# A two-layer hybrid decoder step: the scans of both recurrent mixers moved into projections, and filler matmuls of the norm gaps removed

**Profiler page.** The page is one execution under the profiler, slowest core; times in us unless marked ns, Lnnn a source line. Parts: engine busy times, 40 slices in busy tenths (PEclk is TensorE's granted clock), DMA queues, the critical chain, the costliest instruction groups (busy, mean ns, idle before and its releaser), DMA issues.

```text
span 2244.2 us, 27574 instructions
## 1 busy us (share of the span) xinstructions
PE 2058.1 (92%) x10563; PEld 1666.2 (74%) x10563; DVE 1434.9 (64%) x1638; ACT 1132.6 (50%) x1177; POOL 148.3 (7%) x179
## 2 busy tenths in 40 slices
PE   7887689989999998879889999999999999999995
PEld 6775576646999898646548788888888888888884
DVE  5417823343555654564335888888888888888884
ACT  4132122223444455103123877777777777777773
POOL 2001301010000000330010100000000000000000
PEclk9997789989999998679999999999999999999998
DMA  6331435464687353246553999999999999999992
GB/s 157 106 95 57 145 100 207 168 234 131 226 281 235 112 166 117 84 116 238 186 202 132 370 361 383 373 369 378 370 381 361 386 355 391 366 381 364 395 364 76
DMA packets 184174, 556.60 MB, mean 248 GB/s; under 512 B 12606, under 2 KB 15898, under 8 KB 183686
## 3 DMA queue, kind: packets, MB, share of 16 engines
q1 hardware_dynamic: 165326, 475.96, 58.7%
q0 software_dynamic: 17472, 74.82, 10.2%
q10 hardware_dynamic: 1296, 4.72, 0.5%
HBM read 533.76 MB, written 34.90 MB: 253 GB/s over the span
## 4 chain that ended last, share of the span: by engine, by line
PE 80%; DVE 12%; DMA 3%; ACT 3%; issue 2%; POOL 0%; POOLq 0%; DVEq 0%; ACTq 0%; SPq 0%
PE banks L1330 28%; PE banks L1321 14%; PE banks L740 7%; PE banks L772 6%; PE banks L773 5%; PE banks L774 5%; PE banks L792 4%; PE banks L1109 2%; DMA arena<-in_cache_mem_k 1%; PE banks L822 1%; PE banks L1342 1%; DVE arena L1953 1%; DMA arena<-in_xa_wq 1%; DVE arena L2023 1%; DVE arena L2164 1%
## 5 line engine op out<-in xcount | busy, mean ns | idle before, releaser
L2248 DVE TENSOR_TENSOR expert_parts<-arena,expert_parts 128x2048 fp32r<-128x2048 f32 x224 | 509.2, 2289 | 65.7 <-ACT expert_parts L1666 65.6
L1666 ACT ACTIVATE expert_parts<-arena 128x2048 fp32r<-128x2048 f32 x224 | 428.6, 1917 | 110.0 <-PE banks L1330 89.3
L1330 PE MATMUL banks<-expert_parts,token_parts 128*128 128x512 f32 x1920 | 459.5, 397 | 3.6 <-DVE token_parts L2251 3.6
L1330 PEld LDWEIGHTS banks<-expert_parts,token_parts 128*128 128x128 f32 x1920 | 360.1, 188 | 90.7 <-issue 3.8
L772 PE MATMUL banks<-token_parts,weight_parts 128*128 128x264 f32 x960 | 281.3, 293 | 31.6 <-DVE weight_parts L1723 11.2
L2248 DVE TENSOR_TENSOR weight_parts<-arena,weight_parts 128x2048 fp32r<-128x2048 f32 x112 | 255.8, 2290 | 60.0 <-ACT weight_parts L1666 60.0
L773 PE MATMUL banks<-token_parts,weight_parts 128*128 128x264 f32 x960 | 278.6, 290 | 0.0
L774 PE MATMUL banks<-token_parts,weight_parts 128*128 128x264 f32 x960 | 278.3, 290 | 0.0
L1723 DVE TENSOR_TENSOR weight_parts<-arena,weight_parts 128x1024 fp32r<-128x1024 f32 (+1 forms) x146 | 171.6, 1193 | 139.9 <-ACT weight_parts L1370 126.4
L1666 ACT ACTIVATE weight_parts<-arena 128x2048 fp32r<-128x2048 f32 x112 | 215.0, 1921 | 60.7 <-PE banks L1321 37.8
L1370 ACT ACTIVATE weight_parts<-arena 128x1024 fp32r<-128x1024 f32 (+1 forms) x146 | 150.1, 1035 | 186.0 <-PE banks L774 156.9
(11 more groups left out here) (429 smaller groups left out, 2306.5 us busy)
## 6 DMA issues: line engine op xcount, KB each, us to landing
arena<-in_moe_w_gate SPq DMA_DIRECT2D x112, 1024.0 KB, 7.7
arena<-in_moe_w_up SPq DMA_DIRECT2D x112, 1024.0 KB, 7.3
arena<-in_moe_w_down SPq DMA_DIRECT2D x112, 1024.0 KB, 7.3
arena<-in_ev_w_in SPq DMA_DIRECT2D x36, 512.0 KB, 3.7
arena<-in_cache_mem_k POOLq DMA_DIRECT2D x16, 1024.0 KB, 6.7
arena<-in_cache_mem_v POOLq DMA_DIRECT2D x16, 1024.0 KB, 6.0
arena<-in_od_w_in SPq DMA_DIRECT2D x32, 512.0 KB, 3.8
token_rows<-in_x_prompt POOLq DMA_DIRECT2D x25, 512.0 KB, 5.3
```

The lines of the kernel that those rows point to most:

```text
L1330: last = mm(ps[:, 2 * (kind == "up") + half, :], x, w[:, k * width + half * SL:k * width + (half + 1) * SL], start=(c == 0 and w is hi and ...
L1666: f(parts_of(u)[0], raw_of(u), ACT.Copy).then_inc(S("hi_made"), 1)
L2248: TT(lo, raw_of(u), hi.bitcast(F32), ALU.subtract).then_inc(S("lo_made"), 1)
```

**Timings so far.**

| | before |
|---|---|
| three runs, us | 2240.7, 2239.31, 2233.41 (median 2239.31) |
| profiled execution, us | 2245.91 |
| its span, us | 2244.2 |
| PE busy | 2058.1 us, 92% |
| PEld busy | 1666.2 us, 74% |
| DVE busy | 1434.9 us, 64% |
| ACT busy | 1132.6 us, 50% |
| POOL busy | 148.3 us, 7% |
| mean granted TensorE clock | 0.946 |

**Task.**

```python
def mixer_even(h, conv0, ssm0, ...):
    u, v, z, xbc, dt = split(h @ w_in)
    u = gelu(u)
    v = layernorm(gelu(v))
    ya = u * (tril(ws) @ v + bs)                  # 8 groups, chunks of 128 tokens
    xbc = silu(causal_dwconv(xbc, conv0))
    xs, bm, cm = split(xbc)
    dtf = softplus(dt + dt_bias)
    y, ssm_new = ssd_scan(xs, dtf, a, bm, cm, ssm0)  # 16 heads, state 64 x 128 each
    yb = group_rmsnorm((y + d_skip * xs) * silu(z))  # 2 groups
    return concat(ya, yb) @ w_out

def mixer_odd(h, s0, lb, ...):
    q, f, i, g = split(h @ w_in)
    fg = lb + (1 - lb) * sigmoid(f)
    q, k, logf = silu(q), 1 - fg, log(fg)
    o, s_new = gla_chunked(q, k, i, logf, s0)     # 8 heads, state 128 x 128 each, chunks of 64
    return group_rmsnorm(o) * silu(g) @ w_out     # one group to a head
```

**Change tried.** The results of the program stay the same; its orders, some buffers and some engines change.

- **Even mixer, order.** z is projected before v. Then come, in this order, the turns of dt and the sample scales, the transposes of x (now emptied by VectorE), of B, the sample rows, the products of C and B, the decay matmuls, the conv tails, and the first two cumulative sums. ScalarE does the conv's SiLUs before it empties z, and the softplus step of dt after four tiles of z.
- **Scan inside v.** `beside_v` issues the steps of the scan at points of v's projection. The scan's tiles use banks 4 and 6 with semaphores of their own (`take_side`). v is first copied raw, its Gelu comes after the scan.
- **u.** The mean of v is now summed inside u, the squares later in it, and the spreads of six samples stand at other points. VectorE takes the samples in another order: 0, 1, centring of v, 2, 3, root and scaling, 4, masks of the gate weights, 5, the gating, 6, 7, then the product with z.
- **State decays.** GpSimd's two multiplications go; ScalarE does each as 8 instructions of 128 columns with a scale for every partition (`decay_s0`, `decay_h`).
- **Gate bias.** The bias is split into a high and a low float32r row, and two one-row matmuls of 256 columns take the place of two float32 ones of 128 for a tile.
- **out0** starts when the first gated chunk is there (`half_ready`), and the group squares are summed at the 8th point (was the 5th).
- **Odd mixer.** fg, logarithm, cumulative scan, exponentials and their products go by chunk of channels. Transposes, attention and updates stand inside g (`beside_g`, 32 points, banks 4 to 7). Heads and their square sums alternate; VectorE does all head norms before the sample loop; six state buffers in place of four, of which two are loaded early.
- **Norm gaps.** `stay_busy` and its calls go.

```diff
-            return ps[:, n % 4, :]
+            return ps[:, (n - first["logit"] + 1) % 4, :]
...
+        weights("z", w0[:, 2048:3072])
         weights("v", w0[:, 1024:2048])
-        weights("z", w0[:, 2048:3072])
...
-                    g.tensor_tensor(s0[b % 4], s0[b % 4], exc[:, :, b:b + 1].broadcast_to([P, DC, P]), ALU.mult) \
-                        .then_inc(S("s0_decayed"), 1)
...
+            pool.wait_ge(S("y_ssd_done"), 8)
+            load_s0(2), load_s0(3)
+            pool.wait_ge(S("side_emptied"), TURNS + 2)
             g.dma_start(o["ssm_prompt"][0, 0].rearrange("g h p n -> (g h p) n").rearrange("(c p) n -> p c n", p=P),
...
+            for b in range(1, NB + 1):
+                pool.wait_ge(S("s0_used"), b)
+                g.dma_start(ssm_out[b - 1].rearrange("(c p) n -> p c n", p=P), s0[(b - 1) % 4]) \
+                    .then_inc(S(f"state_stored{(b - 1) % 2}"), 16)
+                if 4 <= b + 2 < NB:
+                    load_s0(b + 2)
...
+                    pool.wait_ge(S("side_done"), later_done(ATT + 1))
+                    load_h(0), load_h(1)
...
-                    load_h(0), load_h(1), load_h(2), load_h(3)
-                    for b in range(NB + 1):
-                        if b < NB:
-                            pool.wait_ge(S(f"state_loaded{b % 4}"), 32 + 16 * (b // 4 + 1))
-                            g.tensor_tensor(st[b % 4], st[b % 4], es[:, :, b:b + 1].broadcast_to([P, DC, P]), ALU.mult) \
-                                .then_inc(S("h0_decayed"), 1)
...
+                    pool.wait_ge(tile_done, n_of("ho7") + 1)
+                    load_h(2), load_h(3), load_h(4)
+                    pool.wait_ge(S("hgrn_stored"), 16)
+                    load_h(5)
...
-            def stay_busy():
-
-                for c in range(DC):
-                    mm(ps[:, 6, 0:2 * P], ones, at(PERS + 8384, 2 * P), start=(c == 0), stop=(c == DC - 1))
...
-            stay_busy()
...
-            project("v", HT, DC, D)
...
+            project("z", HT, DC, D)
+
+            pe.wait_ge(S("mixer_by_scalar"), SAMPLE_SCALES)
...
-            project("z", HT, DC, D)
...
+                b = take_side(n_csb(i))
...
+            v_steps = [0]
+
+            def beside_v():
+
+
+                i = v_steps[0]
+                v_steps[0] += 1
+                if i in (1, 3, 5, 7):
+                    ssd(i // 2)
+                    csb(i // 2 + 2)
+                if i in (8, 9):
+                    states(i - 8)
+                if i == 10:
+                    pe.wait_ge(S("side_emptied"), STATES + 2)
+                    ssd(4)
+                    csb(6)
+                if i == 12:
+                    ssd(5)
+                    csb(7)
+                if i == 13:
+                    ssd(6)
+                if i == 15:
+                    ssd(7)
+                    for half in range(2):
+                        b = take_side(TURNS + half)
+                        for c in range(4):
+                            last = tr(b[:, c * P:(c + 1) * P], sfin[:, (4 * half + c) * P:(4 * half + c + 1) * P], ident)
+                        last.then_inc(S("side_done"), 1)
+
...
+            csb(0), csb(1)
+            project("v", HT, DC, D, beside_v)
...
-                if i % 2 == 0 and i // 2 < 6:
-                    spread_bc(i // 2)
-                if i == 8:
+                if i in (0, 1, 4, 7, 11, 14):
+                    spread_bc((0, 1, 4, 7, 11, 14).index(i))
+                if i == 3:
                     pe.wait_ge(S("y_ssd_used"), 8)
+                    pe.wait_ge(S("v_gelu"), DC)
+                    for c in range(DC):
+                        last = mm(ps[:, 7, 0:T], ones, V[:, c, :], start=(c == 0), stop=(c == DC - 1))
+                    last.then_inc(S("mixer_sums"), 1)
+                if i == 9:
...
+                if i == 9:
...
+            pe.wait_ge(S("mixer_by_vector"), BIAS_LO)
             for h in range(8):
                 b = take(n_of("mixA", h))
+                for part in (bs_hi, bs_lo):
+                    mm(split(b[:, 0:TP], 2), onehot_r[32:33, 0, :],
+                       part[:, h * P:(h + 1) * P].unsqueeze(1).broadcast_to([1, 2, P]), start=(part is bs_hi), stop=False)
                 for j in range(2):
-                    mm(b[:, j * P:(j + 1) * P], v_tm[:, j, h * P:(h + 1) * P], wsT[:, h, :], start=True, stop=False)
-                    last = mm(b[:, j * P:(j + 1) * P], ones[32:33, :], bsr[:, h * P:(h + 1) * P], start=False, stop=True)
+                    last = mm(b[:, j * P:(j + 1) * P], v_tm[:, j, h * P:(h + 1) * P], wsT[:, h, :], start=False, stop=(j == 1))
...
+            def half_ready(c):
+
+
+                if c < DC:
+                    pe.wait_ge(S("ya_ready"), c + 1)
+                else:
+                    pe.wait_ge(S("yb_ready"), c - DC + 1)
...
-                if out_steps[0] == 5:
+                if out_steps[0] == 8:
...
+            project("out0", UZ, 16, D, beside_out, half_ready)
...
-                stay_busy()
                 if l == 0:
                     square_sums(k_pre + 2)
-                    stay_busy()
...
+            def beside_g():
+
+
+                s = g_steps[0]
+                g_steps[0] += 1
+                if s in (2, 3, 5, 6):
+                    turn_i((2, 3, 5, 6).index(s))
+                if s in (8, 9):
+                    turn_samples(s - 8)
+                if s in (10, 11, 12, 13):
+                    turn_k(s - 10)
+                if s in (14, 16):
+                    attend((s - 14) // 2)
+                if s in (18, 19, 21, 22, 24, 25, 27, 28):
+                    update((18, 19, 21, 22, 24, 25, 27, 28).index(s))
+
...
+            project_split("g", D, between=beside_g)
+            for h in range(9):
+                if h == 8:
+                    head_squares(7)
+                    break
+                b = take(n_of(f"ho{h}"))
                 if h == 0:
...
+            def decay_s0(b_):
+
+                act.wait_ge(S(f"state_loaded{b_ % 4}"), 16 * (b_ // 4 + 1))
+                for c in range(DC):
+                    last = f(s0[b_ % 4][:, c, :], s0[b_ % 4][:, c, :], ACT.Copy, scale=exc[:, c, b_:b_ + 1])
+                last.then_inc(S("s0_decayed"), 1)
...
+            for i in range(5):
                 lmat(i)
-            copies("sfT", [ssm_o[:, 4 * i:4 * i + 4, :].rearrange("p c n -> p (c n)") for i in range(2)])
+            copies("v", [V[:, c, :] for c in range(4)], lambda b: b[:, 0:T])
+            for i in range(5, 8):
+                lmat(i)
+            act.wait_ge(S("mixer_by_vector"), SCALES_READY)
...
+            decay_s0(2), decay_s0(3)
...
-            f(E[:, :, 0:TP], BC[:, :, 0:TP], ACT.Exp).then_inc(S("e_ready"), 1)
+            for c in range(DC):
+                f(E[:, c, 0:TP], BC[:, c, 0:TP], ACT.Exp).then_inc(S("e_ready"), 1)
+            make_hi(range(hi_count[0], hi_count[0] + 2))
+            for c in range(DC):
+                act.wait_ge(S("e_used"), c + 1)
...
+            def decay_h(b_):
+
+                act.wait_ge(S(f"state_loaded{b_ % 4}"), 32 + 16 * (b_ // 4 + 1))
+                for h in range(8):
+                    last = f(hs[b_ % 6][:, h, :], hs[b_ % 6][:, h, :], ACT.Copy, scale=es[:, h, b_:b_ + 1])
+                last.then_inc(S("h0_decayed"), 1)
...
+                if h in (4, 6):
+                    decay_h(h // 2 - 2)
+            for b_ in range(2, NB):
+                decay_h(b_)
...
+            sample_state(0), sample_state(1)
+            dve.wait_ge(S("mixer_sums"), MEAN)
+            for c in range(DC):
+                last = STT(out=V[:, c, :], in0=ps[:, 7, 0:T], scalar=-1.0 / D, in1=V[:, c, :], op0=ALU.mult, op1=ALU.add)
+            last.then_inc(S("mixer_by_vector"), 1)
+            sample_state(2), sample_state(3)
...
+            sample_state(6), sample_state(7)
...
+            for h in range(8):
+                dve.wait_ge(empty["a"], emptied(n_of(f"hn{h}"))[1])
+                link(v.reciprocal(BC[:, h, 0:TP], BC[:, h, 0:TP]))
+                link(STT(out=E[:, h, 0:TP], in0=E[:, h, 0:TP], scalar=par[:, CN + h:CN + h + 1], in1=BC[:, h, 0:TP],
+                         op0=ALU.mult, op1=ALU.mult))
```

More of the change, by code:

```diff
@@ L944, in _ @@
[L944 to L954 removed]
+                        .then_inc(S("side_done"), 1)
```

619 lines of the change are left out of this document (331 added, 288 removed).

**Predicted.** TensorE was taken to bound the kernel (80% of the chain of waits), with VectorE's chain setting the pace in the scans. Terms -51.6 - 16 - 15 + 6 = -77 from the median 2239.3 gave 2162 us, range 2128 to 2198.

**Effect.** Change in run time: -3.3%.

The changed kernel takes 2165.38 us (median of 4 runs, 2164.35 to 2166.38) beside 2239.9 us before (4 runs): a ratio of 0.9673, 95% interval 0.9654 to 0.9692, 74 us less. The forecast was 2162 us, in a range of 2128 to 2198. The total came out within 4 us, but not every term of it did: one gain was 5 us smaller than forecast, another 9 us larger, a cost was twice its size, and these offset each other.

What follows compares the result with a forecast made beforehand.

Steps and rivals of the forecast that it cites:

- The even mixer: Five stretches from the transposes to the output projection, 250.1 us before: forecast 198.5, a gain of 51.6 us.
- The walk through the scan: Scan inside v, followed point by point: only the second states wait, about 1 us; v with the scan 51 us.
- rival B: Scans don't fit inside: late scan steps hold the projection, scan and layer 1 give 10 us each, 2184 us; chance 0.14.
- 11.6 us of slowed additions: Stretch behind u: GpSimd's decay multiply slows eight state additions from 1.22 to 2.67 us, 11.6 too much; decays move to ScalarE.
- f to the updates: Odd mixer's projections f, q, i, g with moved transposes, attention and updates: 130.9 us to 115, gain 16, bounds 6 and 22.
- Heads and sample loop: Odd mixer, 80.3 us before: heads 26, loop 34 at the low clock, tail 5; forecast 65, gain 15, bounds 12 and 29.
- Rival A: Full clock holds in small matmuls: loop 21 us instead of 34, gate matmuls 3 less, restarts nothing; 2140 us, chance 0.20.
- The norm gaps: Constants taken out before dense work: two restarts of 2.5 us and about 1 in the router, cost 6, bounds 0 and 10.
- about 1 in the router: Router behind an emptied norm gap: a loss of about 1 us, part of the 6 us cost.
- C: Stretches mixing dense and small matmuls (v, u, g) fall to the lower clock: slower by 49 us, 2288 us; chance 0.04.
- D: The change doesn't do what it says: waits come back one stage later, gain 0 to 6 us, 2236 us; chance 0.04.

Runs made afterwards that it cites:

- after_g_outside: The changed kernel with g's projection whole and the transposes, attention and updates issued behind it: 2161.77 us, ratio to the kernel before 0.9649.

**Why the prediction was right, and where its steps were not.**

**The even mixer.** Forecast a gain of 51.6 us, measured 52.5 (251.5 us to the square sum before, 199.0 after). By stretch, forecast and after: transposes 14.5 and 11.7, v with the scan 51 and 49.6, u 40.5 and 42.0, from u to the last gate matmul 21.5 and 21.9, output projection 71 and 72.5. The walk through the scan, point by point, held: rival B would have shown waits of 3 us or more in v, and the whole stretch has 2.6 us of idle, of which 1.02 stand before the second states, where the walk had put 1.

The step that failed here is a reason, not a size. For the stretch behind u I credited the decays' move with ending 11.6 us of slowed additions. The additions did fall to 1.22, but slowing them to 1.92 again costs 1.2 us of this stage. What shortened it, as far as it was undone, is a sum of moves that cover for each other, two samples behind the gating (3.0 alone), the decays (1.2 alone), the two together 7.5, and the bias (4.5). These are 12 of the 22 us that went; the samples' earlier start inside u wasn't undone, and that it gives the rest is not shown. And the gate matmuls took 15.4 us, from 224.0 to 239.4, not 9: the third tile waited 2.1 us, and from it on TensorE ran at the low level. That the waits ahead of them nearly went made up for it, so that 21.9 came out beside 21.5 is luck.

**f to the updates.** Forecast a gain of 16, measured 10.6. One term was mis-sized. The moved work was taken at 13.8 us, its price at full clock in one run; among the projection's matmuls it took 16.1, and the projection lost 3.3 more at the changes. This was an assumption that no row of before could show, as no stretch there alternates split and side matmuls this often; it needed a bound. Besides, f starts at 0.72 behind its emptied gap, and with the constants back this stage is 3.1 us shorter; the forecast had booked that loss under the gaps. The 8.51 us wait of the earlier trace rows did go, to 1.13 before g, and `after_g_outside`, which has the same 1.13, shows that the side work's place didn't do it. The cutting of the exponentials by chunk is the cause that is left; it was not undone by itself.

**Heads and sample loop.** Forecast a gain of 15, measured 24.1. The step that failed took 34 us for the loop at the low clock, "as the same reads ran so". Rival A's mechanism held here: the heads ran at 0.95 right behind g, and from the third sample on the reads took 1.91 us; the loop was 23.4 us. The heads of before, at 0.50 with hardly a pause, stood behind a 3.07 us wait for VectorE; these stand behind g's dense matmuls. `after_g_outside` bears this out in part: behind the same wait its heads start at 0.51, but they rise after 5 us, and why those of before stayed low for 17.7 is open. The norms' price, 8 x 2.75, was right: 8 x 2.65.

**The norm gaps.** Forecast a cost of 6 us with bounds of 0 and 10, measured 12 to 15. The sign and the places were right, the size was not: "about 1 in the router" was 7. I priced a restart as the loss of a few us of projection. In the router 64 small matmuls stand behind the gap that didn't raise the clock, and all 15.8 us of them ran at 0.50, as the heads of the earlier trace rows had shown a stream of small matmuls can. The two restarts were sized about right, 1.5 and 2.6 us in the means where 2.5 each was forecast (this profile's 4.2 in gate, up and down is the upper end of the scatter); the 0.7 us by which the two gaps themselves grew were left out.

**The sum.** -52.5 - 10.6 - 24.1 + 12.2 for the four terms, less 0.2 for the rest, is -75.2; the attentions, 5.2 us shorter in this profile of after, make the spans' -80.3 of it. The median moved 74.5, the forecast was 77. That it came so near is luck, an offset of +5.4 and +6.2 against -9.1, and the range of 70 us covered such errors with room to spare.

**The rivals.** A decided in the loop and not in the gate matmuls, nor behind the gaps: 2140 was out of reach without the constants. B, C and D didn't come: no wait in v came to 3 us, the granted clock inside v and u was 1.00, in g 0.96, and the gain was 74 us rather than 0 to 6.

**What to carry to other kernels.**

Before filler matmuls are taken out, price everything up to the next dense stretch at the low clock: a run of small matmuls need not bring the clock back (the router's stayed at 0.50 for all of their 15.8 us), so it can pay for the whole of its length. Moving a vector chain under a projection pays for the chain's waits, not for the matmuls that come with it; where those are most of the moved work, as in g, the interleaving gave no gain. When several moves relieve the same engine, undo them together as well as one by one, since each alone can look worthless. And read a stage in every profile that leaves it alone before a difference of a few us is put down to an edit.

**What the runs showed of the hardware that I had not expected.**

A change between a stream of split float32r matmuls and one of small float32 matmuls costs TensorE some 0.2 us each way (0.22 us a matmul instead of 0.12 at either edge, 1.08 us for eight update matmuls instead of 0.91). ScalarE's decay of a state, eight instructions of 128 columns, took 2.43 to 2.45 us, more than GpSimd's one of 1.92, and the exchange still gained 4.6 us by the medians. And the clock rose in the middle of the sample loop, behind some 9 us of the same matmuls without a pause in after and a sample earlier or later in other runs of the same loop, while the heads of before ran 17.7 us at 0.50 and the router 15.8; what tells these apart stays open.
